# Layer 1 of a decoder trunk: two column tiles of TensorE take two groups of 512 outputs, and rows are turned by transposes

**Profiler page.** The page is one execution under the profiler, slowest core; times in us unless marked ns, Lnnn a source line. Parts: engine busy times, 40 slices in busy tenths (PEclk is TensorE's granted clock), DMA queues, the critical chain, the costliest instruction groups (busy, mean ns, idle before and its releaser), DMA issues.

```text
span 588.4 us, 8814 instructions; the slowest of 8 cores (579.4 to 588.4 us)
## 1 busy us (share of the span) xinstructions
PE 555.6 (94%) x3358; PEld 466.9 (79%) x3358; DVE 330.4 (56%) x695; ACT 230.4 (39%) x404; POOL 66.3 (11%) x121
## 2 busy tenths in 40 slices
PE   8499999999999998989999999999897999999994
PEld 7398888888888898989999999999765665444363
DVE  4435666666655476899999996737737101000023
ACT  4412252342332525547566663612615024112044
POOL 8201020120220100520000000014210000000000
PEclk9889999999999999989999999999999589999998
DMA  8990321412413344857787779598799059999910
GB/s 237 320 326 33 127 87 59 143 52 93 144 37 107 107 145 148 282 165 225 220 243 234 238 235 304 158 320 309 204 335 342 12 146 284 329 340 328 323 74 18
DMA packets 32905, 115.21 MB, mean 196 GB/s; under 512 B 3552, under 2 KB 5216, under 8 KB 32864
## 3 DMA queue, kind: packets, MB, share of 16 engines
q1 hardware_dynamic: 32864, 114.66, 61.4%
HBM read 114.38 MB, written 0.26 MB: 195 GB/s over the span
## 4 chain that ended last, share of the span: by engine, by line
PE 81%; DVE 9%; DMA 3%; ACT 3%; SPq 1%; issue 1%; POOL 0%; ACTq 0%; DVEq 0%
PE bank L1330 16%; PE bank L1446 14%; PE bank L1332 7%; PE bank L1305 7%; PE bank L1346 6%; PE bank L1218 4%; PE bank L1220 4%; PE bank L1219 4%; PE bank L1248 4%; DMA x_res<-x_cols 3%; PE bank L1459 3%; PE bank L1225 2%; PE bank L1513 1%; PE bank L1512 1%; DVE x_res L971 1%
## 5 line engine op out<-in xcount | busy, mean ns | idle before, releaser
L1330 PE MATMUL bank<-parts,w_hi 128*128 128x388 f32 (+1 forms) x528 | 154.0, 364 | 4.2 <-DVE w_lo L767 2.2
L1332 PE MATMUL bank<-parts,w_lo 128*128 128x194 f32 (+1 forms) x528 | 133.2, 252 | 0.0
L1330 PEld LDWEIGHTS bank<-parts,w_hi 128*128 128x128 f32 x528 | 100.2, 190 | 5.2 <-issue 4.3
L767 DVE TENSOR_TENSOR w_lo<-w_raw,w_hi 128x1024 fp32r<-128x1024 f32 x82 | 98.2, 1222 | 8.8 <-ACT w_hi L522 8.7
L1332 PEld LDWEIGHTS bank<-parts,w_lo 128*128 128x128 f32 x528 | 101.8, 193 | 0.0
L522 ACT ACTIVATE w_hi<-w_raw 128x1024 fp32r<-128x1024 f32 x82 | 83.8, 1049 | 17.2 <-DMA w_raw<-weights 11.5
L1305 PE MATMUL bank<-x_res,w_raw 128*128 128x192 f32 x256 | 50.7, 342 | 8.2 <-DMA x_res<-x_cols 8.2
L1218 PE MATMUL bank<-parts,w_hi 128*128 128x512 f32 x128 | 55.5, 433 | 0.8 <-DVE parts L775 0.8
L1305 PEld LDWEIGHTS bank<-x_res,w_raw 128*128 128x128 f32 x256 | 44.2, 202 | 8.7 <-DMA x_res<-x_cols 8.7
L1220 PE MATMUL bank<-parts,w_lo 128*128 128x512 f32 x128 | 50.3, 393 | 0.0
L1219 PE MATMUL bank<-parts,w_hi 128*128 128x512 f32 x128 | 50.1, 392 | 0.0
(11 more groups left out here) (210 smaller groups left out, 844.6 us busy)
## 6 DMA issues: line engine op xcount, KB each, us to landing
w_raw<-weights SPq DMA_DIRECT2D x158, 512.0 KB, 6.3
w_turns<-weights SPq DMA_DIRECT2D x30, 512.0 KB, 14.2
w_left<-weights SPq DMA_DIRECT2D x24, 512.0 KB, 14.9
scratch<-x_cols SPq DMA_DIRECT2D x4, 512.0 KB, 9.6
x_res<-x_cols SPq DMA_DIRECT2D x1, 768.0 KB, 19.5
out_cols<-scratch SPq DMA_DIRECT2D x2, 128.0 KB, 1.8
p_raw<-p_cols SPq DMA_DIRECT2D x1, 192.0 KB, 19.3
vec<-vec_cols SPq DMA_DIRECT2D x1, 83.0 KB, 12.8
```

Of the source, the lines that this page charges most:

```text
L767: dve.tensor_tensor(lo_part(v), raw_unit(v), f32(hi_part(v)), ALU.subtract).then_inc(lo_ready, 1)
L1330: pe.matmul(bank[:, BANK[g] + m, 0:2 * width], hi_part(u)[:, at_], both, start=k == 0, stop=False)
L1332: ins = pe.matmul(bank[:, BANK[g] + m, 0:width], lo_part(u)[:, at_], x[:, k, 0, :], start=False, stop=k == kt - 1)
```

**Old kernel.**

| | us |
|---|---|
| runs | 589.62, 589.91, 607.86; median 589.91 |
| profiled execution, its own time | 590.08 |
| its span on core 1, the slowest | 588.4 |
| spans of cores 0 to 7 | 586.1, 588.4, 582.4, 584.8, 580.4, 581.0, 587.4, 579.4 |
| mean granted TensorE clock, cores 0 to 7 | 0.965, 0.965, 0.979, 0.968, 0.981, 0.978, 0.969, 0.985 |
| busy on core 1 | PE 555.6 (94%), DVE 330.4, ACT 230.4, POOL 66.3 |

**Task.**

```python
q = x @ w_q + b_q                                   # 1024 -> 1024, 16 heads of 64
s = q . k * 64**-0.5 - slope * dist                 # 4 kv heads, window 128, shared K/V from kv_w
o = softmax([s, sink])[..., :-1] . v                # -> 1024
x = layer_norm(ALPHA * x + o @ w_out + b_out)       # attention output
gu = x @ w_gate_up                                  # 1024 -> 2 x 2816
x = layer_norm(ALPHA * x + (silu(gu[..., :2816]) * gu[..., 2816:]) @ w_down)   # 2816 -> 1024
x = layer_norm(ALPHA * x + sigmoid(x @ w_gate + b_gate) * (p @ w_up))          # 1024 -> 1024, p has 256
```

**Patch.** The second column tile no longer takes the odd values of k. For each k, the first tile takes 512 outputs and the second another 512 ("sides") with the same stationary tile, so a row group has 1024 outputs and runs over all k. There are 11 row groups in place of 21; the sixth of gate-up has 256 gate and 256 up outputs. Nothing is left to add over k, and the turn is `pe.transpose` against the identity; both halves of a turned tile are used. ACT copies each row bank in two halves, `turn` waits for each, and the turn of the last gate-up group moves behind k = 3 of the down product. Weights are packed on the host so that a unit holds one k and both sides (in the sixth gate-up group, two values of k). DVE's and ACT's readers take a side where they took a row group; `gate1` and `silu1` are twice as large; `fold` and its four copies on DVE go.

```diff
 STAT = (0, 4, 6)
 
-R_UP, R_Q, R_AO, R_GU, R_DN, R_GA = 0, 2, 4, 6, 6 + GUG, 8 + GUG
+GU1G = 6
+R_UP, R_Q, R_AO, R_GU, R_DN, R_GA = 0, 1, 2, 3, 3 + GU1G, 4 + GU1G
 
 
...
 
+def gu1_tiles(i):
+
+    return min(4, FT - 4 * i)
+
+
 def turned_bank(r):
     return (6 if r < R_Q else 2) + r % 2
 
 
 def xs_end(r):
 
-    if r < R_Q:
-        return U_UP1 + (r - R_UP + 1)
-    if r < R_AO:
-        return U_Q + 4 * (r - R_Q + 1)
     if r < R_GU:
-        return U_AO + 4 * (r - R_AO + 1)
+        return (U_Q, U_AO, U_GU1)[r]
     if r < R_DN:
-        return U_GU1 + 4 * (r - R_GU + 1)
-    if r < R_GA:
-        return U_DN1 + FT // 2 * (r - R_DN + 1)
-    return U_GA1 + 4 * (r - R_GA + 1)
+        return min(U_GU1 + NT * (r - R_GU + 1), U_DN1)
+    return (U_GA1, UNITS)[r - R_DN]
 
 
 def trunk(nc, w_in, x_in, p0_in, p1_in, vec_in, out):
...
@@ -250,9 +249,9 @@
         up1 = cut(NT * OWN).rearrange("p (k s) -> p k s", k=NT)
         cut = carver(scratch, after)
         xn1, t1 = (cut(NT * OWN).rearrange("p (k s) -> p k s", k=NT) for _ in range(2))
-        gate1 = cut(4 * OWN).rearrange("p (k s) -> p k s", k=4)
+        gate1 = cut(NT * OWN).rearrange("p (k s) -> p k s", k=NT)
         mean1, msq1, var1, std1, inv1 = (cut(OWN) for _ in range(5))
-        silu1 = cut(2 * OWN).rearrange("p (k s) -> p k s", k=2)
+        silu1 = cut(4 * OWN).rearrange("p (k s) -> p k s", k=4)
 
         dist, col_s, far_t = sb("dist", [P, MAIN]), sb("col_s", [P, MAIN]), sb("far_t", [P, MAIN])
         soft = sb("soft", [P, 7, NT])
...
@@ -384,9 +383,9 @@
 
             return ap.unsqueeze(1).to_broadcast([P, tiles, ap.shape[1]])
 
-        def turned_tiles(r, a, b):
-
-            return bank[:, turned_bank(r), a * P:b * P].rearrange("p (k s) -> p k s", s=P)[:, :, 0:OWN]
+        def turned_tiles(r, side, tiles=slice(0, 4)):
+
+            return bank[:, turned_bank(r), :].rearrange("p (k two s) -> p two k s", two=2, s=OWN)[:, side, tiles, :]
 
         @block.sync
         def _(sp):
...
@@ -660,16 +659,15 @@
                 if r >= 2:
 
                     act.wait_ge(turned, r - 1)
-                act.activation(rows[r % 2], bank[:, row_bank(r), :], ACT.Copy).then_inc(rows_r, 1)
-
-            for i in range(2):
-                copy_rows(R_UP + i)
-
-            for i in range(2):
-                act.wait_ge(turned, R_UP + i + 1)
-                act.activation(up1[:, 4 * i:4 * i + 4, :], turned_tiles(R_UP + i, 0, 4), ACT.Copy).then_inc(up1_r, 1)
+                for half in range(2):
+                    at_ = slice(256 * half, 256 * half + 256)
+                    act.activation(rows[r % 2][:, at_], bank[:, row_bank(r), at_], ACT.Copy).then_inc(rows_r, 1)
+
+            copy_rows(R_UP)
+            act.wait_ge(turned, R_UP + 1)
+            for side in range(2):
+                act.activation(up1[:, 4 * side:4 * side + 4, :], turned_tiles(R_UP, side), ACT.Copy).then_inc(up1_r, 1)
             copy_rows(R_Q)
-            copy_rows(R_Q + 1)
             act.wait_ge(ga_nrm, 6)
             for u in range(2):
...
@@ -718,12 +716,11 @@
 
             copy_rows(R_AO)
             load_table(ACT.Sqrt)
-            copy_rows(R_AO + 1)
             squares1(0)
             norm1(0)
             load_table(ACT.Silu)
-            for i in range(GUG + 1):
-                if i < GUG:
+            for i in range(GU1G + 1):
+                if i < GU1G:
                     copy_rows(R_GU + i)
                 if i:
                     r = R_GU + i - 1
@@ -731,24 +728,19 @@
                     if i >= 2:
 
                         act.wait_ge(hid1_r, i - 1)
-                    act.activation(silu1, turned_tiles(r, 0, 2), ACT.Silu).then_inc(silu1_r, 1)
+                    n = gu1_tiles(i - 1)
+                    act.activation(silu1[:, 0:n, :], turned_tiles(r, 0, slice(0, n)), ACT.Silu).then_inc(silu1_r, 1)
             load_table(ACT.Sqrt)
             copy_rows(R_DN)
-            copy_rows(R_DN + 1)
             squares1(1)
             norm1(1)
             load_table(ACT.Sigmoid)
             copy_rows(R_GA)
-            copy_rows(R_GA + 1)
-            for i in range(2):
-                r = R_GA + i
-                act.wait_ge(turned, r + 1)
-                if i:
-
-                    act.wait_ge(ple1_r, 1)
+            act.wait_ge(turned, R_GA + 1)
+            for side in range(2):
                 for m in range(4):
-                    c = C_PG + NT + 4 * i + m
-                    ins = act.activation(gate1[:, m, :], turned_tiles(r, m, m + 1)[:, 0, :], ACT.Sigmoid,
+                    c = C_PG + NT + 4 * side + m
+                    ins = act.activation(gate1[:, 4 * side + m, :], turned_tiles(R_GA, side)[:, m, :], ACT.Sigmoid,
                                          bias=vec[:, c:c + 1])
                 ins.then_inc(gate1_r, 1)
             squares1(2)
...
             dve.wait_ge(xhi_r, NT)
             dve.memset(a_mat, 0.0).then_inc(a_r, 1)
             dve.memset(q_t[:, 0:Q0], 0.0).then_inc(q_r, 1)
-            dve.wait_ge(consts, 4)
-            for a in range(2):
-                for b in range(2):
-                    dve.tensor_copy(fold[a * OWN:(a + 1) * OWN, b * OWN:(b + 1) * OWN],
-                                    ident[a * OWN:(a + 1) * OWN, a * OWN:(a + 1) * OWN]).then_inc(consts, 1)
             def scores_of(h):
 
...
@@ -1105,12 +1092,11 @@
                         squares(2, j)
             norm_own()
             normed(2, G_KV, C_KV)
-            for i in range(2):
-                r = R_Q + i
-                dve.wait_ge(turned, r + 1)
+            dve.wait_ge(turned, R_Q + 1)
+            for side in range(2):
                 for j in range(4):
-                    c = C_BQ + 4 * i + j
-                    ins = dve.tensor_scalar(q_s[:, 4 * i + j, :], turned_tiles(r, j, j + 1)[:, 0, :],
+                    c = C_BQ + 4 * side + j
+                    ins = dve.tensor_scalar(q_s[:, 4 * side + j, :], turned_tiles(R_Q, side)[:, j, :],
                                             vec[:, c:c + 1], ASCALE, ALU.add, ALU.mult)
                 ins.then_inc(q_ok, 1)
...
 
-            for i in range(2):
-                r = R_AO + i
-                dve.wait_ge(turned, r + 1)
-                dve.wait_ge(xr1_r, NT)
-                ks = slice(4 * i, 4 * i + 4)
-                dve.tensor_tensor(y1[:, ks, :], y1[:, ks, :], turned_tiles(r, 0, 4), ALU.add).then_inc(y1_r, 1)
+            dve.wait_ge(turned, R_AO + 1)
+            dve.wait_ge(xr1_r, NT)
+            for side in range(2):
+                ks = slice(4 * side, 4 * side + 4)
+                dve.tensor_tensor(y1[:, ks, :], y1[:, ks, :], turned_tiles(R_AO, side), ALU.add).then_inc(y1_r, 1)
...
-                r = R_GU + i
+            for i in range(GU1G):
+                n = gu1_tiles(i)
                 dve.wait_ge(silu1_r, i + 1)
-                dve.tensor_tensor(mid1[:, 2 * i:2 * i + 2, :], turned_tiles(r, 2, 4), silu1, ALU.mult
-                                  ).then_inc(hid1_r, 1)
-            for i in range(2):
-                r = R_DN + i
-                dve.wait_ge(turned, r + 1)
...
@@ -1429,53 +1412,51 @@
             pe.wait_ge(gb_hi, 3)
             ws_plain(G_KV, U_KV, NT, xk, lambda k: (xhi_r, 3 * NT + k + 1), ((gb_r, 1), (ga_cen, 4)), 2)
 
-            def xs_group(r, u0, kt, x, ready=None, turned_between=False):
+            def xs_group(r, u0, kt, x, ready=None, width=512, between=None):
 
 
                 if r >= 2:
 
-                    pe.wait_ge(rows_r, r - 1)
-                for i in range(kt // 2):
-                    u = u0 + i
+                    pe.wait_ge(rows_r, 2 * (r - 1))
+                for k in range(kt):
+                    u, at = u0 + 2 * k * width // UNIT, 2 * k * width % UNIT
                     if ready is not None:
-                        pe.wait_ge(*ready(2 * i + 1))
-                    pe.wait_ge(*landed(u))
-                    for k in (2 * i, 2 * i + 1):
-
-                        half = slice(k % 2 * OWN, k % 2 * OWN + OWN)
-                        ins = pe.matmul(bank[half, row_bank(r), :], x[:, k, :],
-                                        raw_unit(u)[:, (k % 2) * 512:(k % 2 + 1) * 512], start=i == 0,
-                                        stop=i == kt // 2 - 1)
-                    ins.then_inc(unit_used, 1)
-                    if turned_between and i == 1:
-                        turn(r - 1, (y1_r, 3))
-
-            def turn(r, free=None):
-
-                pe.wait_ge(rows_r, r + 1)
+                        pe.wait_ge(*ready(k))
+                    if at == 0:
+                        pe.wait_ge(*landed(u))
+                    for side in range(2):
+                        half = slice(OWN * side, OWN * side + OWN)
+                        ins = pe.matmul(bank[half, row_bank(r), 0:width], x[:, k, :],
+                                        raw_unit(u)[:, at + side * width:at + (side + 1) * width], start=k == 0,
+                                        stop=k == kt - 1)
```

(65 more changed lines are left out.)

26 lines of the change are left out of this document (13 added, 13 removed).

**Outcome.** Run time went down by 1.4%.

The changed kernel took 580.55 and 580.59 us (two other executions, 601.17 and 601.86, in which two cores of one die ran at a mean clock of 0.92, are left out as disturbed, as is one of 607.86 of the kernel before), against 588.9 to 589.9 for the kernel before: a ratio of 0.986, 95% interval 0.982 to 0.990. The forecast was 579.5 with a range of 574.5 to 583.5, and a change within 2% was held the likeliest (0.62).

A forecast was written before the change was run, and what follows sets the result against it. PE's order of work was taken to set the time, with the loads close under it. Work -11.7, clock +1.2 and loads +0.3 make -10.2 us from 590.08, so 579.9; the forecast was 579.5 us, range 574.5 to 583.5.

The forecast's parts named there:

- The turns: Gate-up: eleven turns become six, 0.56 us per four-tile turn; stage 41.4 us from 51.1, -9.2 us with the moved turn.
- Start of layer 1: Layer-1 start: two folding turns become a wait and one turn, -0.9 us, or -0.5 if copies start late.
- The first product of gate-up and of the PLE gate: Start of both stages: the product waits for one normed tile, no longer two; -0.3 us each.
- The turn inside the PLE gate: Gate product: the turn inside it goes, -1.25 us.
- the end: End of gate product: eight sigmoids in line, the shorter turn pays for it; 0, between -0.3 and +0.5 us.
- The clock after Q: Thin stretch after Q: clock falls, scores of most cores at half; +1.2 us, ends 0 and +2.5.
- rival 1: Attention: the idle before the products with V goes and they start at full clock; 3 to 5 us, 575.5; chance 0.22.
- The end of the attention output: From its product to the statistics: 2.2 us after the product in place of 2.1, +0.1 us.
- rival 3: Ends of attention output and down: clock falls there too, each about 1.5 us; 582.5 us; chance 0.13.
- The loads: Last weight units of down: slack of 10 us shrinks to about 1; +0.3 us, ends 0 and 1.5.

The follow-up runs named there:

- e1: Changed kernel with turns as matmuls against the identity in place of transposes; 582.4 to 582.6 us, ratio 0.991 to the kernel before.
- e9: Changed kernel with every transpose of a turn issued twice, repeated run; gate-up 43.65 us in six cores, no whole time given.
- e6: Changed kernel with every transpose of a turn issued twice, first run, on a chip with low granted clock; no whole time given.
- e3: Changed kernel with four more weight buffers (35 in place of 31); 577.3 to 580.4 us, ratio 0.984 to the kernel before.

**Why the prediction was right, and where it was not.**

**The turns.** 41.4 us forecast for gate-up, 41.48 measured; e1 shows that both parts, count and form, were priced rightly. Start of layer 1 -0.9, measured -0.85. The first product of gate-up and of the PLE gate -0.3 each, measured -0.33. The turn inside the PLE gate was worth its 1.25 us: from the start of the product to the first copy it is 7.12 us on core 7, against 8.37 on core 1 before. From that copy to the statistics it is 0.29 more (3.61 against 3.32), from the statistics to the end 0.31 less, so the end came to 0 as forecast.

**The clock after Q.** A fall in most cores, 1.2 us late at the transposes: six of eight cores, 0.8 to 1.2 us, and 0.3 more as V's transposes ran at half too. What the step did not carry to its end is rival 1, which came true in part: only one core of eight had about 16 us for the products with V, three of eight before. But that one was the slowest core, and the 3 to 5 us of rival 1 did not come. From the start of layer 1 to the attention output the median core took 42.5 us, against 42.6 before, where the forecast's terms give 0.4 more.

**The end of the attention output: a step that failed.** +0.1 us was forecast, with the statistics 2.2 us after the product, and the clock priced there only as rival 3. The stretch is 0.53 us longer at full clock (9.67 against 9.14), because the table load had lost its cover; PE is then busy for 0.8 of 2.7 us, and in six of eight cores the statistics ran at half, 1.5 us more, the size that rival 3 gave. The other two had begun the attention output at half (10.8 and 10.9 us to the statistics) and kept the clock in the same gap. Rival 3 was half true: at the end of down, where the stretch is some 0.4 us shorter, no core fell. That the table load decides this was not tried by moving it; e9 and e6 show only that 0.44 us more of PE work was enough in five cores.

**The loads: a term mis-sized.** The slack was forecast to shrink from 10 us to about 1 and to cost +0.3. Against e3, which has no such wait, it cost 0.5 to 3.6 us, 1.8 in the median. The place, the last units of down, was right. The step that was off is the landing of the last unit, which the prediction left at 548.6. On core 7 it came at about 550.8, though the attention output had started 2.5 us earlier (472.2, and 474.7 on core 1 before): 78.6 us behind that start in place of 73.9. The queues stand still while PE frees no buffer, and one rate for all units left this out. The four buffers of e3 took all of the cost away.

**Why the total still came out.** By the medians +0.4 is missing for the table load, 1.5 for the second fall and 1.5 for the loads, and on the other side stands the better state of attention and of the slowest core: before, 9.0 us lay between the fastest and the slowest core, now 6.4. Layer 1 gained 8.1 us in the median core and the forecast was 10.2; the whole time gained 8.3 to 9.3. Between the slowest cores of the two profiles layer 1 gained only 6.8 us (158.8 to 152.1, before rounding 158.83 and 152.06). The other 2.7 us of the span lie ahead of layer 1, which starts at 429.6 on core 1 before and at 426.8 on core 7 after, while over the eight cores the median start is the same (426.5 and 426.6). The change, which takes only four small copies on DVE out of what lies ahead of layer 1, gives no reason for these 2.7 us. So the forecast was near by errors of both signs, and by luck in which core was the slowest.

**What to carry to other kernels.**

When two passes become one, look at what each engine did between them: here a table load and half of the sigmoids had been covered by the second pass, and came into line with its end. Before filling a gap to keep the clock, follow the clock to the next long stage: filling one gap moved the fall to a costlier place in most cores, and only with both filled did all cores start the products with V at full clock; even then the fall came later, in part at the start of the attention output. And where a queue is at 0.98 busy, a saving on the engine beside it of the size of its slack should bring its buffers with it.

**What the runs showed of the hardware.**

Four transposes of 128 x 128 float32 stand 0.11 us apart and a turn costs 0.59 us between column-tiled products, 1.02 when each is issued twice (8 records) and 1.08 with matmuls (8 records). A gap of 2.7 us with four transposes in it was followed by half clock in 11 of 11 cores that came to it at full clock; with eight transposes or eight matmul records, in none of 9. Two things went with no fall as well: five cores of the changed kernel and e3 that had begun the attention output at half kept full clock through the same gap, and at the end of down, where the gap with four transposes is 0.4 us shorter, none of 16 cores fell. The products with V, 64 columns wide, did not keep the full clock on any core: it fell within them even where they began at full (0.65 over the 13.9 us above). And on three of the four chips used for the experiments the clock was granted at about 0.81 for long stretches of PE work, gate-up at 50.4 us for 41.5.
